# Both MLP products of a two-layer diffusion transformer step by one level of Strassen's algorithm

**Profiler page.** How to read it: one execution, slowest core, us unless ns; L and a number is a source line. 1 busy time by engine, 2 the same in 40 slices (tenths; PEclk the granted TensorE clock), 3 DMA queues, 4 the chain that set the end, 5 groups by cost and what they waited for, 6 DMA issues and landing times. The chain is left out here.

```text
span 3753.1 us, 48865 instructions
## 1 busy us (share of the span) xinstructions
PE 3454.9 (92%) x18386; PEld 2894.2 (77%) x18386; DVE 1898.5 (51%) x2787; ACT 1100.8 (29%) x2020; POOL 1396.2 (37%) x1122
## 2 busy tenths in 40 slices
PE   7898997888899999999988999798899999999996
PEld 4676776777788888888867777677778888888885
DVE  3047555774744434434552764487574344344347
ACT  3211154772511111111152113477433111111114
POOL 3337555101533332332364574430135323223232
PEclk9999998999999999999999999999999999999998
DMA  8677537512111111111017764744201111111101
GB/s 277 216 236 228 195 122 201 120 61 82 33 36 46 34 40 40 35 45 34 29 56 247 222 203 158 206 111 121 82 12 46 45 34 40 40 34 46 34 23 57
DMA packets 285273, 368.50 MB, mean 98 GB/s; under 512 B 16887, under 2 KB 203493, under 8 KB 283782
## 3 DMA queue, kind: packets, MB, share of 16 engines
q1 hardware_dynamic: 211586, 212.63, 19.5%
q10 hardware_dynamic: 73476, 152.83, 12.0%
HBM read 275.48 MB, written 81.53 MB: 95 GB/s over the span
## 5 line engine op out<-in xcount | busy, mean ns | idle before, releaser
L773 POOL TENSOR_TENSOR RH<-RAW,ONE 128x512 fp32r<-128x512 f32 x400 | 419.4, 1069 | 1517.4 <-PE PS L939 682.1
L939 PE MATMUL PS<-HH,RH 128*128 128x512 f32 (+1 forms) x2744 | 613.5, 367 | 45.8 <-issue 20.0
L939 PEld LDWEIGHTS PS<-HH,RH 128*128 128x128 f32 x2744 | 471.0, 195 | 166.7 <-issue 90.0
L939 PE MATMUL PS<-HL,RH 128*128 128x512 f32 (+1 forms) x2744 | 584.4, 356 | 0.0
L939 PE MATMUL PS<-HH,RL 128*128 128x512 f32 (+1 forms) x2744 | 578.8, 353 | 0.0
L2570 DVE SCALAR_TENSOR_TENSOR XT<-PS,ADA,XT 128x512 f32<-128x512 f32 (+1 forms) x704 | 453.9, 662 | 244.0 <-PE PS L1431 240.5
L939 PEld LDWEIGHTS PS<-HL,RH 128*128 128x128 f32 x2744 | 465.7, 191 | 73.8
L939 PEld LDWEIGHTS PS<-HH,RL 128*128 128x128 f32 x2744 | 460.5, 189 | 70.9
L2095 ACT ACTIVATE RB<-PS 128x512 f32<-128x512 f32 (+1 forms) x192 | 100.9, 526 | 1389.0 <-PE PS L939 1389.0
L2554 DVE TENSOR_TENSOR PS<-PS,RB 128x512 f32<-128x512 f32 (+1 forms) x192 | 117.1, 610 | 744.9 <-ACT RB L2095 744.9
L776 POOL TENSOR_TENSOR RL<-RAW,RH 128x512 fp32r<-128x512 f32 x240 | 315.7, 1315 | 97.8 <-ACT RH L1920 93.2
(11 more groups left out here) (265 smaller groups left out, 4627.7 us busy)
## 6 DMA issues: line engine op xcount, KB each, us to landing
RAW<-in_w_mlp_dram SPq DMA_DIRECT2D x128, 512.0 KB, 3.9
ADW<-in_w_ada_dram ACTq DMA_DIRECT2D x80, 512.0 KB, 5.7
RAW<-const_dram SPq DMA_DIRECT2D x52, 512.0 KB, 4.1
RAW<-in_w_in_dram SPq DMA_DIRECT2D x44, 512.0 KB, 5.0
z_scratch<-ZST ACTq DMA_DIRECT2D x40, 256.0 KB, 2.9
x_scratch<-XT SPq DMA_DIRECT2D x4, 2560.0 KB, 12.8
QH<-q_hi SPq DMA_DIRECT2D x32, 320.0 KB, 9.8
QL<-q_lo SPq DMA_DIRECT2D x32, 320.0 KB, 11.0
```

What stands on the lines that cost most here:

```text
L773: nc.gpsimd.tensor_tensor(RH[:, s, part], RAW[:, p, part], ONE[:].broadcast_to([128, 512]), ALU.mult)\
L939: mm = pe.matmul(out, w[:, s, k * 128:(k + 1) * 128], m(k), start=(n == 0 and k == 0), stop=(n == 2 and k == KT - 1))
```

**Old kernel.**

| what | value |
|---|---|
| median time, 3 runs | 3748.73 us |
| span of the profiled execution | 3753.1 us |
| TensorE busy (of the span) | 3454.9 us (92%), 18386 products |
| VectorE, ScalarE, GpSimd busy | 1898.5, 1100.8, 1396.2 us |
| TensorE busy in 1300 to 1700 us (inside the first MLP stretch) | 398.03 of 400 us, clock 1.00 |
| the same of VectorE, ScalarE, GpSimd | 163.43, 45.67, 126.41 us |
| TensorE busy in 1000 to 1050 us (its start) | 42.42 of 50 us, clock 0.90 |
| DMA moved in 1300 to 1700 us | 38 GB/s |

**Task.**

```python
def _layer(x, cond, pl, lambda_init, rope=None, ctx_kv=None):
    ...
    y, k, v = _token_mixers(h, pl, lambda_init, rope, ctx_kv)
    x = _layer_norm(DEEPNORM_ALPHA * x + g1 * y, pl['ln1_g'], pl['ln1_b'])
    h = x * (1 + sc2) + sh2
    m = jnp.square(jax.nn.relu(h @ pl['w_mlp1'])) @ pl['w_mlp2']
    x = _layer_norm(DEEPNORM_ALPHA * x + g2 * m, pl['ln2_g'], pl['ln2_b'])
    return x, k, v
```

**Change tried.** The first product takes a pair of hidden tiles (256 columns of the weights) at a time. Its weights are cut into quadrants A11, A12 (first tile; features 0 to 511 and 512 to 1023) and A21, A22 (second tile), the sample activations into B11, B12 (features 0 to 511; tokens 0 to 511 and 512 to 1023), B21, B22. With S1 = A21 + A22, S2 = S1 - A11, S3 = A11 - A21, S4 = A12 - S2 and T1 = B12 - B11, T2 = B22 - T1, T3 = B22 - B12, T4 = B21 - T2 seven products P1 to P7 are made, each in three passes; sums of them that share a chain grow in one PSUM bank, and partial sums are copied out by ScalarE and added by VectorE. Prompt tokens (R0, R1, and R) are multiplied as before. The S are made once per pair by GpSimd, the T once per layer by VectorE. The squared ReLU goes to a DRAM scratch.

All 16 pairs of the first product now run ahead of the second product, which takes quads of four hidden tiles: two by two tiles against the two halves of the output features, with the hidden activations loaded back and their T made anew in every quad. Products are added to up to two of XT's quadrants through PSUM; the last of the eight quads is multiplied in the ordinary way. XT of the sample tokens is kept in DRAM during the first product and loaded back for the second. Tiles of the old weight ring lie under the new ones, so the next layer's first blocks are loaded and split later than before. PE's, ScalarE's and VectorE's loops over groups are written out.

```diff
+A_OF = {"P1": "A11", "P2": "A12", "P3": "S4", "P4": "A22", "P5": "S1", "P6": "S2", "P7": "S3"}
+B_OF = {"P1": "B11", "P2": "B21", "P3": "B22", "P4": "T4", "P5": "T1", "P6": "T2", "P7": "T3"}
+U_PHASES = [["P1", "P2", "P7", "P6", "P5", "R0", "P4", "P3", "R1"],
+            ["P1", "P7", "P6", "P2", "P5", "R0", "P4", "P3", "R1"]]
+U_CHAIN = {"P1": "a", "P6": "a", "P5": "a", "P3": "a", "P7": "b", "P4": "b", "P2": "c"}
+D_PHASES = ["R", "P1", "P2", "P6", "P7", "P5", "P4", "P3"]
+D_MADE_A = [["A11", "A12", "A21", "A22", "S2", "S3", "S4", "S1"]] + \
+    [["A11", "A12", "S2", "S3", "A21", "A22", "S4", "S1"]] * (QUADS - 2) + [["A11", "A12", "A21", "A22"]]
...
@@ sync (loads and stores) @@
+                for g in range(1, QUADS):
+                    for name, freed in (("BP", "BP"), ("B12", "T3"), ("B11", "T1"), ("B21", "T4")):
+                        sp.wait_ge(db_op.sem, db_op.at(l, d_made_b(g - 1, freed)))
+                        load_hidden(g, name)
+                    sp.wait_ge(da_sum.sem, da_sum.at(l, 4 * g))
+                    load_rows(g, 1)
+                    sp.wait_ge(db_op.sem, db_op.at(l, d_made_b(g - 1, "B22")))
+                    load_hidden(g, "B22")
+                    sp.wait_ge(da_op.sem, da_op.at(l, d_made_a(g - 1, "S1")))
+                    load_rows(g, 0)
...
@@ gpsimd @@
+                u_low(0, "A11")
+                u_low(0, "A12")
+                for name in ("S3", "S1", "S2"):
+                    u_summed(0, name)
+                for name in ("S3", "S2", "S1"):
+                    u_low(0, name)
+                for i in range(4):
+                    t_low("T3", i)
+                u_summed(0, "S4")
+                u_low(0, "S4")
+                for i in range(4):
+                    t_low("T1", i)
+                u_low(0, "A22")
+                u_low(0, "A21")
                 low_of_norm(l, 0, 2)
-                with pool.Fori(0, 5) as i:
-                    for q in range(12):
-                        split(l, B_MLP + 4 + q, i, 12)
...
+                for g in range(QUADS):
+                    for name in D_MADE_A[g]:
+                        if name == "S2":
+                            d_summed(g, "S3")
+                            d_summed(g, "S2")
+                        if name == "S4":
+                            d_summed(g, "S4")
+                        if name == "S1":
+                            d_summed(g, "S1")
+                        d_low(g, name)
...
@@ tensor @@
+                def u_product(p, ph):
+                    name, bank = A_OF[ph], U_BANK[p % 2][U_CHAIN[ph]]
+                    pe.wait_ge(u_op.sem, u_op.at(l, u_made_at(p, name)))
...
+                    ao = UO[name]
+                    for n, (x, y) in enumerate(((0, 0), (0, 1), (1, 0))):
+                        for k in range(4):
+                            mm = pe.matmul(PS[:, bank, :], ao[:, x, k, :], u_b(ph, y, k),
+                                           start=(start and n == 0 and k == 0),
+                                           stop=(n == 2 and k == 3), skip_group_check=True)
+                    mm.then_inc(u_phase.sem, 1)
...
+                            if ph == "P7":
+                                pe.wait_ge(t_lo_pool.sem, t_lo_pool.at(l, 4))
+                            if ph == "P6":
+                                pe.wait_ge(t_lo_dve.sem, t_lo_dve.at(l, 4))
+                            if ph == "P5":
+                                pe.wait_ge(t_lo_pool.sem, t_lo_pool.at(l, 8))
+                            if ph == "R0":
+                                pe.wait_ge(h_ready.sem, h_ready.at(l, 16))
...
+                def d_product(g, ph, j):
+                    a, b = A_OF[ph], B_OF[ph]
+                    if j == 0:
+                        pe.wait_ge(da_op.sem, da_op.at(l, d_made_a(g, a)))
+                        pe.wait_ge(db_op.sem, db_op.at(l, d_made_b(g, b)))
+                    for n, (x, y) in enumerate(((0, 0), (0, 1), (1, 0))):
+                        for i in range(2):
+                            mm = pe.matmul(PS[:, d_bank(g, ph, j), :], d_a_tile(a, x, i, j), d_b_tile(g, b, y, i),
+                                           start=(ph in ("P1", "P2", "P7") and n == 0 and i == 0),
+                                           stop=(n == 2 and i == 1), skip_group_check=True)
+                    mm.then_inc(d_psum.sem, 1)
...
+                for g in range(QUADS - 1):
+                    for ph, j in D_TILES:
+                        pe.wait_ge(d_evac.sem, d_evac.at(l, d_bank_free(g, ph, j)))
...
@@ vector @@
+                for g in range(QUADS - 1):
+                    for ph in D_PHASES:
+                        for j in range(8 if ph == "R" else 4):
+                            evacuate(g, ph, j)
+                        if g + 1 < QUADS - 1:
+                            d_low_b(g + 1, {"R": "BP", "P1": "B11", "P2": "B21", "P6": "T2", "P7": "T3", "P5": "T1",
+                                            "P4": "T4", "P3": "B22"}[ph])
+                            for name in {"P1": ("T1",), "P2": ("T2", "T3"), "P6": ("T4",)}.get(ph, ()):
+                                d_sum_b(g + 1, name)
...
```

More of the change, by code:

```diff
@@ new lines, in d_bank_free, with d_targets, d_before @@
+def d_bank_free(g, ph, j):
+    at = d_at(g, ph, j) - 1
+    if ph == "R":
+        before = [n for n in range(at) if d_bank(*D_SEQUENCE[n]) == d_bank(g, ph, j) and D_SEQUENCE[n][:2] != (g, ph)]
+    else:
+        before = [n for n in range(at) if d_bank(*D_SEQUENCE[n]) == d_bank(g, ph, j)]
+    return before[-1] + 1 if before else 0
+def d_targets(g, ph, j):
+    if g == QUADS - 1:
+        return j, ph
+    return (j, 2) if ph == "R" else (D_TO[ph][0] + j, D_TO[ph][1])
+def d_before(g, ph, j):
+    at = d_at(g, ph, j) - 1
+    same = [n for n in range(at) if d_targets(*D_SEQUENCE[n]) == d_targets(g, ph, j)]
+    return same[-1] + 1 if same else 0
@@ L187, with __init__, all @@
 class Signal:
-    def __init__(self, sem, per_layer, start=0):
-        self.sem, self.per_layer, self.start = sem, per_layer, start
+    def __init__(self, sem, per_layer, start=0, own=None):
+        self.sem, self.per_layer, self.start, self.own = sem, per_layer, start, own or per_layer
+    def all(self, l):
+        return self.at(l, self.own)
     def at(self, l, k):
@@ new lines, in program @@
+    HLF = place("HLF", [128, KT, T], F32, WS + KT * T * 4)
+    XR = place("XR", [128, KT, T], F32R, XT_O)
+    UO = {n: place(f"UO{n}", [128, 2, 4, 128], F32R, at_kb(kb)) for n, kb in
+          (("A22", 8), ("A21", 12), ("A11", 16), ("A12", 20), ("S3", 24), ("S2", 28), ("S1", 32), ("S4", 36))}
+    TS = {n: place(f"TS{n}", [128, 4, 128], F32, at_kb(kb)) for n, kb in (("S3", 40), ("S1", 42), ("S2", 44))}
+    UC = {n: place(f"UC{n}", [128, 512], F32, at_kb(kb)) for n, kb in (("C11", 46), ("C21", 48), ("C22", 50), ("C12", 52))}
@@ new lines, in program @@
+    UR = place("UR", [128, 2, 256], F32, at_kb(54))
+    TH = place("TH", [128, 2, 4, 512], F32R, HID_O)
+    DA = {n: place(f"DA{n}", [128, 2, 2, 512], F32R, o) for n, o in
+          (("A11", HID_O), ("A12", HID_O + 8192), ("A21", at_kb(16)), ("A22", at_kb(24)), ("S3", at_kb(32)))}
+    DA["S1"] = DA["A21"]
+    DR = {n: place(f"DR{n}", [128, 2, 512], F32, at_kb(kb)) for n, kb in
+          (("BP", 40), ("B11", 44), ("B21", 48), ("B12", 8), ("B22", 52), ("T2", 12))}
+    DR["T1"], DR["T3"], DR["T4"] = DR["B11"], DR["B12"], DR["B21"]
@@ new lines, in d_a, with d_a_tile, b_slot @@
+    def d_a(name, part):
+        if name in ("S2", "S4"):
+            k = 0 if name == "S2" else 4
+            return (HH, HL)[part][:, k:k + 4, LS:T]
+        return DA[name][:, part]
+    def d_a_tile(name, part, i, j):
+        if name in ("S2", "S4"):
+            k = 2 * i + j // 2 + (0 if name == "S2" else 4)
+            return (HH, HL)[part][:, k, LS + 128 * (j % 2):LS + 128 * (j % 2) + 128]
+        return DA[name][:, part, i, 128 * j:128 * j + 128]
+    def b_slot(g, name):
+        return (3, 1) if name == "BP" and g == QUADS - 1 else B_SLOT[name]
@@ new lines, in program @@
+        u_sum = signal("u_sum", 4 * PAIRS)
+        u_hi = signal("u_hi", 8 * PAIRS)
+        u_op = signal("u_op", 8 * PAIRS)
+        u_phase = signal("u_phase", 9 * PAIRS)
+        u_kept = Signal(hft_psum.sem, 3 * PAIRS, 2 * TT)
+        u_relu = Signal(hf_sin.sem, 3 * PAIRS, 2)
+        u_read = signal("u_read", 6 * PAIRS)
+        h_made = Signal(fout_ready.sem, 6 * PAIRS, TT)
+        h_out = {n: Signal(first.sem, first.per_layer, first.own) for n, first in
+                 zip(("C11", "C22", "C21", "C12", "R"), (*v_stored, new_v_stored))}
@@ new lines, in program @@
+        da_sum = signal("da_sum", 4 * (QUADS - 1))
+        da_hi = signal("da_hi", 8 * QUADS - 4)
+        da_op = signal("da_op", 8 * QUADS - 4)
+        db_in = {n: Signal(first.sem, QUADS * 16, done) for n, first, done in
```

(228 more changed lines are left out.)

738 lines of the change are left out of this document (451 added, 287 removed).

**After the run.** The kernel needs nearly the same time, 0.38% more.

The changed kernel takes 3763.57 us (median of 8 runs, 3757.27 to 3765.80) against 3749.22 us of the kernel before beside it: the ratio is 1.0038, with a 95% interval of 1.0028 to 1.0048. It is slower by 0.4%, though TensorE makes 720 products fewer (17666 for 18386). The profiled execution has a span of 3764.0 us (before: 3753.1).

What follows compares the result with a forecast made beforehand. TensorE was taken to set the pace in both MLP stretches: 164 us saved, less 36 for starts, 24 for quads and 8 for handovers and layer boundary, leaves 96, so 3652 us. Expected 3650 us, between 3608 and 3700.

Steps and rivals of the forecast that it cites:

- The products left out: Both MLP products: 360 sample products of 512 columns fewer per layer, 720 in all, saving 164 us.
- The products' price: TensorE in the MLP stretches: 0.2275 us per 512-column product, 0.12 us per 256-column one.
- The first product's steady state: First MLP product behind its start: the forecast listed no loss there.
- The start of the first product: TensorE waits for T3, T2, T1 and the prompt chunk: 26 us idle per layer against 8, 36 us more in all.
- The quads: Second product: operand chain holds back VectorE's evacuation of P7, about 2 us in each of twelve quads, 24 us.
- The late weight load: Second product: 1 MB load after S1, in the chain delaying P7's evacuation; 512 KB lands in 3.9 us.
- The handover: The two handovers between the products and the layer boundary: about 8 us lost.
- the hidden activations' trip through DRAM: Between the two products: hidden, since R, P1 and P2 run first.
- The sum: Whole kernel: 164 us saved less 68 us given back makes 96 us, so 3652 us.
- The forecast's slower case: Operand chain starves every quad by 10 us and starts cost 35 us each: 3775 us; chance of slower 0.06.

**Why the prediction was wrong.**

**The main cause of the outcome.** The products left out were worth about 164 us, as forecast. They were lost again to waits of TensorE, the largest of them in the second product, which goes by quads of four hidden tiles. VectorE makes there, in one queue in order, both the evacuations that free PSUM banks and the operands of the next quad (low parts and the sums T). The evacuations of P6 stood behind five such operand passes, from B11's low part to T3, and in the first quad those of R behind eleven. With VectorE's order changed (ScalarE's and the load queue's follow), and no work left out, the kernel took 3662.9 us, 0.9785 of the kernel before beside it (1.0038 for the changed kernel), so about 95 us less; a quad of this kind fell from 58.0 us on average to 49.6. The wait also needed passes that GpSimd's work beside them lengthened (below, under the quads).

**The products' price: right.** The forecast's 0.2275 us for a 512-column product and 0.12 for a 256-column one hold in the changed kernel: a pair takes 24.97 us, where 84 x 0.2275 + 48 x 0.12 makes 24.9, and a quad without waits 49.6.

**The first product's steady state: right.** The forecast put nothing there. Fifteen pairs of hidden tiles run without a gap at 24.97 us each.

**The start of the first product: right in kind, too small.** The forecast had 26 us of idling per layer against 8 before, 36 us more in all. The changed kernel spends 47 us per layer above its products there (72.3 - 25.0) and the kernel before 20 (69.7 us to 1048.9, less 49.4 of products), 27 more per layer, 54 in all. The waits that were forecast came, for T3's low part (12.8 us), T2's (9.5) and the prompt chunk (5.6), and make about 28 us for the 26. What was missed is the wait ahead of P1 (9.9 us, which the profile puts down to no releaser) and the clock: the mean granted clock of that stretch is 0.74, where the kernel before had 0.88. This was read from the traces; no run changed it.

**The quads: the step that failed.** The forecast had a chain from R through S1, a late 1 MB weight load and the operands end on VectorE's evacuation of P7, held back "by a few us", at "about 2 us in each of twelve quads". The waits do end on VectorE's evacuations, but mostly on P6's, and cost 8.4 us in each of ten quads, 84 us (the seventh quad of a layer, in which no sums T are made, takes 49.7 us without a wait). What the forecast left out is VectorE's own queue: which operand passes stand ahead of each evacuation, and how long they take. The only price it gave a VectorE pass was some 0.7 us per 512 columns; a pass of 1024 took 1.2 us with GpSimd idle, and 2.6 to 3.4 us with GpSimd at work. With GpSimd's passes at that place narrowed to 16 columns, the same VectorE passes in the same order took 1.2 us and the wait was gone. The late weight load, the chain's head in the forecast, is a part: with that load left out the quad still took 52.9 us, so the load was about 5 of the 8.4 us. These three shares overlap, because each only decides how far the queue is behind when P6 is finished; reordering alone or GpSimd alone removes all of the wait.

**The handover: the second step that failed.** The prediction allowed 8 us for both handovers between the products and the layer boundary, and took the hidden activations' trip through DRAM to cost nothing, because R, P1 and P2 run first. R and P1 did run, but VectorE's queue had all operands of the first quad ahead of R's evacuations, and waited 8.8 us for the reloaded B12 in front of them, so TensorE stood 14.4 us for the bank of P2. The first quads took 79.5 and 77.7 us, 29 more than their products, 58 in all. With the second product made in the ordinary way, over the same trip through DRAM, the handover cost 1 us. VectorE's order is only part of this one: with it changed, the first two quads of both layers still lost 48 of 75 us, to other waits, among them 9 us per layer for a weight operand of GpSimd's. What would remove the rest was not tested.

**The sum.** 54 + 84 + 58 = 196 us were given back, for 68 forecast. Against 164 us saved that makes 32 us slower. Some 21 us came back in smaller places: behind its start the kernel before spends 10 us per layer above its products (844 us for 834), the changed kernel about 4 besides the terms above, and outside the MLPs the changed kernel is 8.6 us shorter. That leaves the 11 us between the profiled executions (14 us between the medians). Of the two Strassen products the first one pays and the second one, queued like this, does not: with the second made in the ordinary way the kernel took 3697.0 us, 0.9872 of the kernel before.

The forecast's slower case, 3775 us, had an operand chain that starves every quad by 10 us and starts that cost 35 us more each, where 8.4 and 27 were measured. It had the right place, and its chance of 0.06 was too small; that it lands so near the measured time is partly luck, since it had nothing for the 58 us of the handovers.

**What to carry to other kernels.**

Before counting on fewer products, write down the queue of the engine that empties PSUM, in its order, with every new operand pass in it, and ask how far it is behind at each bank's next use; VectorE, busy for 59% of the span here, still held TensorE up in most rounds. Price passes between two SBUF operands by rows in which the neighbour engine was at work. Where a new stage begins, put the evacuations of its first products ahead of operands that wait for a load.

**What the runs showed of the hardware.**

A VectorE pass of 128x1024 with both inputs in SBUF took 1.21 us when it began with GpSimd idle, and 2.6 to 3.4 us when GpSimd was already at work; GpSimd's own passes went from 2.40 to 3.4 us. Two rows of the second quad show it: the VectorE pass began 0.84 us behind the GpSimd pass and ended 1.08 us behind its end.

```profile
1513.81 2.40 POOL L1263 TENSOR_TENSOR DAA<-DW,DAA 128x1024 fp32r<-128x1024 f32 x1 [4.13 <-ACT DAA L2510]
1514.65 2.64 DVE L3175 TENSOR_TENSOR HL<-DRBP,HH 128x1024 fp32r<-128x1024 f32 x1 [1.17 <-ACT HH L2527]
```

The evacuations, with one input in PSUM and one in SBUF, took 2.71 us for four throughout. The Trainium skill, page "SBUF — State Buffer", section "Who interferes with whom", states that a VectorE instruction with two SBUF inputs contends with a GpSimd instruction that reads SBUF, and that one with at most one SBUF input is not affected outside VectorE's two-port modes; the section "SBUF: two separate sides" adds that whichever starts first holds the shared ports for its whole instruction and the other is blocked. The trace agrees, with 3.21 us for T1 beside GpSimd, 1.23 us with GpSimd's passes narrowed, and 2.71 and 2.72 us for the evacuations behind it.

In all ten quads with a wait of 4.5 us the granted clock was 0.50 (1.2 GHz) over products right behind it, and there a 512-column product came every 0.43 us for 0.2275 at 1.00 (2.4 GHz). In the quad shown, 5.5 us of waiting cost another 2.8 us that way. With the weight load left out, two waits of 1.3 us per quad cost no slow products (granted clock 1.00).
